# Decay products: two feature halves on different groups of 32 partitions, two PSUM banks a decay

### Which function is being tuned?

```python
for d in range(2):                                   # direction; GATE_RANK = 16, D_KEY = 1024
    z = a_lr[..., d * GATE_RANK:(d + 1) * GATE_RANK] @ w_decay_up[d] + b_decay_up[d]
    log_decay.append(_heads(jax.nn.log_sigmoid(z.astype(jnp.float32)) / GATE_NORM, HEAD_K))
...
cum = jnp.cumsum(log_a, axis=3)                      # in chunks of 64 tokens
q_in, k_in = q * jnp.exp(cum - ref), k * jnp.exp(ref - cum)
scores = jnp.einsum('bhnid,bhnjd->bhnij', q_in, k_in)
q_inter, k_state = q * jnp.exp(cum), k * jnp.exp(last - cum)
```

### What does the change do?

The low-rank values and the decay weights are laid out four times instead of twice: both directions on partitions 0 to 63 and again on 64 to 127. The second feature half of a decay reads the second copy, and each half has a bank and a signal of its own. Bank 4 joins the turn while the latent heads run, and the two output banks are taken later in a head.

```diff
     def decay(d, h):                                   # TensorE
         num.event += 1
-        bk = banks.next()
-        wait_empty(bk)
         t.wait_ge(l["cg"], 16)
         t.wait_ge(num.alr.empty, num.alr.n)
-        for k in range(2):
-            f = (2 * h + k) * 128
-            done = t.matmul(bk.ap[:, k * 256:k * 256 + 256], m.cg("decay")[32 * d:32 * d + 32, f:f + 128],
-                            m.ALR[32 * d:32 * d + 32, :], start=True, stop=True, tile_position=(32 * d, 0))
-        done.then_inc(bk.full, 1)
+        bks = banks.next(), banks.next()
+        for bk in bks:
+            wait_empty(bk)
+        for k, bk in enumerate(bks):
+            f, r = (2 * h + k) * 128, 64 * k + 32 * d
+            t.matmul(bk.ap[:, 0:256], m.cg("decay")[r:r + 32, f:f + 128], m.ALR[r:r + 32, :], start=True, stop=True,
+                     tile_position=(r, 0)).then_inc(bk.full, 1)
...
     def heads_begin():                                 # TensorE, ScalarE and VectorE alike
-        banks.restrict(6, 7)
+        banks.restrict(4, 6, 7)
...
     def lat_head(h):                                   # on all three
-        st, ob = banks.take(5, signals=False), (banks.take(4), banks.take(5))
+        st = banks.take(5, signals=False)
...
+        ob = banks.take(4), banks.take(5)              # behind both directions
...
     def decay(e, d, h):                                # ScalarE
-        bk, z = banks.next(), m.Z[e % 2]
-        a.wait_ge(bk.full, bk.filled)
+        bks, z = (banks.next(), banks.next()), m.Z[e % 2]
         if e >= 2:
             a.wait_ge(s["kb"], e - 1)
-        for k in range(2):
-            x = a.activation(z[:, k * 256:k * 256 + 256], bk.ap[:, k * 256:k * 256 + 256], ACT.Identity,
-                             bias=m.par("b_decay", 8 * d + 2 * h + k))
-        x.then_inc(bk.empty, 1)
+        for k, bk in enumerate(bks):
+            a.wait_ge(bk.full, bk.filled)
+            a.activation(z[:, k * 256:k * 256 + 256], bk.ap[:, 0:256], ACT.Identity,
+                         bias=m.par("b_decay", 8 * d + 2 * h + k)).then_inc(bk.empty, 1)
...
-        bk, z = banks.next(), m.Z[e % 2]
-        v.wait_ge(bk.empty, bk.n)
+        z = m.Z[e % 2]                                 # VectorE
+        for bk in (banks.next(), banks.next()):
+            v.wait_ge(bk.empty, bk.n)
...
-    alr[:, 0:16] = w2[:, 6144:6160]                    # host layout, weights of the low-rank product
-    alr[:, 32:48] = w2[:, 6160:6176]
+    for r in (0, 64):
+        alr[:, r:r + 16] = w2[:, 6144:6160]
+        alr[:, r + 32:r + 48] = w2[:, 6160:6176]
...
-    dec[0:16] = a["w_decay_up_2"][0, 0]
-    dec[32:48] = a["w_decay_up_2"][0, 1]
+    for r in (0, 64):
+        dec[r:r + 16] = a["w_decay_up_2"][0, 0]
+        dec[r + 32:r + 48] = a["w_decay_up_2"][0, 1]
```

More of the change, by code:

```diff
@@ L1829, in lat_head @@
         yield
+        ob = banks.take(4), banks.take(5)
         a.wait_ge(ob[1].full, ob[1].filled)
@@ L2697, in lat_head @@
         banks.take(5, signals=False)
-        ob = banks.take(4), banks.take(5)
         q, kk = m.Q[:, h * 512:h * 512 + 512], m.K[:, h * 512:h * 512 + 512]
```

### Where does the old version spend its time?

How to read it: one execution, slowest core, us unless ns; L and a number is a source line. 1 busy time by engine, 2 the same in 40 slices (tenths; PEclk the granted TensorE clock), 3 DMA queues, 4 the chain that set the end, 5 groups by cost and what they waited for, 6 DMA issues and landing times.

```text
span 3023.7 us, 40090 instructions
## 1 busy us (share of the span) xinstructions
PE 2941.7 (97%) x16526; PEld 2545.6 (84%) x16526; DVE 2170.4 (72%) x2677; ACT 1454.5 (48%) x1941; POOL 8.5 (0%) x21
## 2 busy tenths in 40 slices
PE   8999999999999999998999999999999999999998
PEld 7888788888888888887887778888878888888886
DVE  5556767889899886789756656558888775555557
ACT  5445555544444444555444444544545444444444
POOL 0000000000000000000000000000000000000000
PEclk9999999999999999999999999999999999999999
DMA  6545234677677785577655445559646765555553
GB/s 251 194 168 195 98 140 151 233 263 260 257 264 265 288 316 208 183 273 273 257 185 181 167 163 190 192 216 344 226 160 251 280 249 183 193 183 193 185 191 112
DMA packets 107237, 648.61 MB, mean 215 GB/s; under 512 B 11920, under 2 KB 11920, under 8 KB 43440
## 3 DMA queue, kind: packets, MB, share of 16 engines
q1 hardware_dynamic: 99936, 621.86, 56.7%
q10 hardware_dynamic: 5184, 16.78, 1.4%
q0 software_dynamic: 1936, 7.41, 0.6%
HBM read 635.52 MB, written 10.49 MB: 214 GB/s over the span
## 4 chain that ended last, share of the span: by engine, by line
PE 91%; DVE 5%; ACT 2%; issue 1%; DMA 1%; SPq 0%; DVEq 0%; ACTq 0%
PE PS L513 50%; PE PS L518 26%; PE PS L554 3%; PE PS L556 3%; PE PS L561 3%; DVE RL L2036 1%; PE PS L791 1%; ACT RH L1194 1%; PE PS L1058 1%; PE PS L930 0%; PE PS L1045 0%; DMA RW<-in_w_ckv 0%; PE PS L976 0%; PE PS L582 0%; PE PS L693 0%
## 5 line engine op out<-in xcount | busy, mean ns | idle before, releaser
L2036 DVE TENSOR_TENSOR RL<-RW,RH 128x1024 fp32r<-128x1024 f32 x974 | 1177.9, 1222 | 544.7 <-ACT RH L1194 538.7
L1194 ACT ACTIVATE RH<-RW 128x1024 fp32r<-128x1024 f32 x974 | 1015.5, 1055 | 768.6 <-PE PS L518 652.0
L513 PE MATMUL PS<-A,RH 128*128 128x512 f32 x4544 | 1162.8, 398 | 35.0 <-ACT RH L1194 10.3
L513 PEld LDWEIGHTS PS<-A,RH 128*128 128x128 f32 x4544 | 827.1, 191 | 193.9 <-issue 37.8
L518 PEld LDWEIGHTS PS<-A,RL 128*128 128x128 f32 x4544 | 624.9, 192 | 45.4
L518 PE MATMUL PS<-A,RL 128*128 128x256 f32 x4544 | 637.9, 284 | 0.0
L513 PE MATMUL PS<-H,RH 128*128 128x512 f32 x2304 | 582.1, 395 | 1.2 <-ACT RH L1194 1.2
L513 PEld LDWEIGHTS PS<-H,RH 128*128 128x128 f32 x2304 | 416.2, 189 | 76.7 <-issue 1.4
L518 PEld LDWEIGHTS PS<-H,RL 128*128 128x128 f32 x2304 | 314.5, 190 | 22.7
L518 PE MATMUL PS<-H,RL 128*128 128x256 f32 x2304 | 321.3, 282 | 0.0
L1201 ACT ACTIVATE LT<-PS 128x512 f32<-128x512 f32 x232 | 138.2, 596 | 326.4 <-PE PS L518 326.3
(11 more groups left out here) (253 smaller groups left out, 1511.6 us busy)
## 6 DMA issues: line engine op xcount, KB each, us to landing
RW<-in_w_fin SPq DMA_DIRECT2D x88, 1024.0 KB, 4.8
G<-in_w_ada SPq DMA_DIRECT2D x160, 512.0 KB, 5.9
RW<-in_w_up SPq DMA_DIRECT2D x64, 1024.0 KB, 4.9
RW<-in_w_down SPq DMA_DIRECT2D x64, 1024.0 KB, 5.2
RW<-in_w_fout SPq DMA_DIRECT2D x44, 1024.0 KB, 4.7
RW<-in_w_v SPq DMA_DIRECT2D x32, 1024.0 KB, 4.9
RW<-in_w_bg SPq DMA_DIRECT2D x32, 1024.0 KB, 4.8
RW<-in_w_k SPq DMA_DIRECT2D x16, 1024.0 KB, 5.0
```

Source lines behind the costliest of these rows:

```text
L513: t.matmul(pair[mm][:, :], wh[:, k, mm * 128:mm * 128 + 128], x2(4 * c + k)[0], start=first and k == 0, stop=False, skip_group_check=True)
L1194: a.activation(m.high(x), m.slot(j)[:, x % 2 * HC:x % 2 * HC + HC], ACT.Copy).then_inc(s["hi"], 1)
L2036: v.tensor_tensor(m.low(x), m.slot(j)[:, x % 2 * HC:x % 2 * HC + HC], m.high(x).bitcast(F32), ALU.subtract).then_inc(s["lo"], 1)
```

### How fast was the old version?

| | |
|---|---|
| Median of three runs | 3023.03 us (3022.83 to 3024.53) |
| Profiled execution, its own time | 3025.02 us |
| Span of the profiled execution | 3023.7 us, mean granted clock 0.989 |
| TensorE matmul busy | 2941.7 us (97%) |
| TensorE weight load busy | 2545.6 us (84%) |
| VectorE busy | 2170.4 us (72%) |
| ScalarE busy | 1454.5 us (48%) |
| Chain that ended last | PE 91%, DVE 5%, ACT 2%, issue 1%, DMA 1% |

### What did the forecast say?

TensorE was taken to bound the kernel where the change acts; twelve decay places at 0.43 us each gave 5.2 us, so 3023.0 - 5.2 = 3017.8 us, predicted as 3018.0 us with a range of 3014.5 to 3022.5 us.

### Did it help?

New time over old: 0.9976, so close to no change.

The changed kernel takes 3016.33 us (median of nine runs, 3011.96 to 3020.14) against 3023.03 us: 6.7 us less, a ratio of 0.9976 with a 95% interval of 0.9966 to 0.9985. Both sets are faster by more than 0.2% in the median, and in both the interval reaches across that line. One run of the kernel before, 3248.07 us at a granted clock of 0.844, fell in a second, slower state of the chip and is left out of the ratios, means and clocks here.

What follows compares the result with a forecast made beforehand.

Steps and rivals of the forecast that it cites:

- The size of one place: At each of eight lone latent decays and four context pairs, TensorE was to be held 0.43 us less.
- TensorE's waits would move along with it: Between 1300 and 1860 us, waits begin when TensorE's earlier products end, so time saved ahead should reach the end.
- the turn over more banks brings no wait that counts: Bank 4 joining the turn adds no wait; transposes that may land in it wait for the same output anyway.
- 3023.0 - 5.2 = 3017.8 us: Whole kernel: time before less 5.2 us, from twelve decay places at 0.43 us each.
- well below 7 us: Limit on the whole gain, taken from the decay products' line being busy for 13.5 us in all.
- the likeliest case, within 0.2%: Whole kernel: a change of at most 0.2% (6.0 us), given chance 0.61, against 0.34 faster and 0.05 slower.

Runs made afterwards that it cites:

- the second set: The unedited change timed again, seven runs beside the follow-up experiments, against the kernel before: 3015.10 us against 3023.36 us, ratio 0.9972.

### Why was the prediction right in its mechanism and short in its sum?

**Main cause.** The two feature halves of a decay run side by side on TensorE once they sit on different groups of 32 partitions, as the two directions of a context pair did already. A lone decay (one direction of a latent head) holds TensorE for 0.63 us instead of 1.06, a context pair 0.64 instead of 1.07. Over eight lone decays and four pairs that is 5.1 us of the 6.7 us measured. With two banks per decay but both halves left on one group of partitions, the kernel took 3023.2 us against 3023.4 before: the groups are the cause, and the banks by themselves are neutral within the noise (3.3 us faster to 2.1 us slower). The Trainium skill says in "TensorE: Matmul & The Clock Gate", Part 3, that products with few contraction rows on distinct row groups run at the same time; the trace agrees, since all four instructions of a lone decay's two groups fit into 0.63 us. The second bank has its reason in the Trainium skill's "PSUM — Partial Sum Buffer", section "PSUM bank collisions raise a hardware error", which has writes from different row tiles into one bank at once raise a hardware error. No run here shows that; both halves in one bank on different groups was not tried for this reason.

**The size of one place was right.** The forecast took 0.43 us for each of twelve places from one comparison: a context pair, twice the instructions of a lone decay but in two groups, took no longer than the lone decay. Measured were 0.42 to 0.43 us at eleven of them and 0.40 us at one.

**That TensorE's waits would move along with it was right as far as the runs can tell**, though the trace of the changed kernel seems to say otherwise: the wait for the modulated latent input grew from 9.6 to 12.3 us. From the start of the first pair to the end of that wait took 121.2, 121.4, 121.5 and 122.5 us in four traces with short pairs, and 121.5, 122.2 and 124.7 us in three with pairs as before. It varies by more than the 1.7 us in question, and one trace against one cannot tell. A larger dose could: with the latent decays as in the change but the context products on two groups and issued twice, the pairs held TensorE 7.3 us longer than with the latent decays alone changed, that stretch took 129.5 us, the kernel 6.8 us longer, and the wait was 10.3 us. Time saved arrives too, as far as the noise lets one see: with the context pairs alone changed the mean was 1.5 us lower than before (standard error 0.6), where 1.7 us were due.

**That the turn over more banks brings no wait that counts was right**: 3023.2 us against 3023.4 us with the new banks and signals but both halves on one group.

**The step that failed is the sum, "3023.0 - 5.2 = 3017.8 us".** It holds only the time for which the decay products hold TensorE and leaves the granted clock where it was; for the same reason the 13.5 us for which all decay products kept TensorE busy did not bound the gain "well below 7 us". Measured were 6.7 us, and 8.3 us in the second set; the first interval (4.5 to 10.3 us) still holds 5.1 us, but the mean of all sixteen runs is 7.4 us below the kernel before, with a standard error of 0.8.

The mean granted clock rose from 0.9892 to 0.9902 (standard errors 0.0001 and 0.0003). Among the runs of one kernel a clock higher by 0.001 went with a time 1.5 us shorter (a line through 120 runs, each taken against the means of its kernel). So 0.0010 is worth an estimated 1.5 us, which with 5.1 us makes 6.6 us. In the trace it is a stretch at 1.2 GHz behind a 1.8 us wait in the second latent head, 8.23 us for instructions that took 6.55 us in the changed kernel. All four kernels in which a lone decay still took 1.06 to 1.07 us have a mean clock of 0.9892 to 0.9896; all three with 0.63 us have 0.9899 to 0.9903, the one with the long context pairs among them. So the clock goes with the latent decays, as a group of kernels against a group: the two kernels nearest each other, 0.9896 and 0.9899, differ by less than their noise. From the end of the wait for the modulated latent input to the end of the last wait of the latent heads took 429.7 to 431.2 us in the four traces with long decays, 425.5 us in the one with the latent decays alone changed, and 424.4 to 424.6 us in the other three with short ones; 3.4 us of that gap are the decays' own time. With the latent decays doubled to 1.07 us the median went back to 3021.8 us, near the 3022.4 us of the kernel with the context pairs alone changed, and the clock to 0.9896.

Why 0.42 us less at each latent decay goes with a higher clock is not settled. The latent heads have a wait of 1.8 us each, four in a run, and the clock fell behind one of them in the traces of the kernel before, of that with the banks alone and of that with the context pairs alone changed, behind two with the latent products doubled and, against the pattern, with the latent decays alone changed, and behind none in both traces of the change and in that with doubled context products. That which wait is hit depends on how far the waits are apart (a head is 0.84 us shorter) is an argument, not shown.

The measured 6.7 us lie inside the range, 1.7 us from its centre. Because of the missing term the likeliest case, within 0.2%, was missed by a little: 0.24% faster, with an interval from 0.15 to 0.34%.

### What carries over to other kernels?

Small products with 32 rows or fewer belong on different groups of partitions when they stand between large ones on a full TensorE: copy the operands to the free partitions in the host's layout, where that costs no transfer, and give every group its own bank, as here. Price it from one place in the trace where two groups already run side by side. Before calling a gain lost because a wait grew, enlarge the work ahead of that wait several times and look whether the time follows; two traces with equal work ahead of it differed by 3 us there. And compare the granted clock over many runs, since a kernel with short waits of TensorE can win or lose a few microseconds by it.

### What did the runs show of the hardware?

- Products on different groups do not merely overlap at their edges. In the kernel before, the program issues the four instructions of direction 0 and then the four of direction 1, yet two start at 1302.6 us and all eight end within 1.14 us; strictly in turn, at the 0.21 us that instructions of one group are apart, the last would begin after some 1.5 us. "TensorE: Matmul & The Clock Gate" in the Trainium skill, Part 3, has the start of products follow program order strictly; here the measurement decides, and it says that a product of another group can start ahead of ones issued before it. The instructions that start in the first 0.3 us, before, in the change, and with context products doubled:

```profile
L976 PE MATMUL PS<-ALR,G x2: 478/478/478, 1302.6 to 1302.6; 32*128 32x256 f32 x2
```

```profile
L977 PE MATMUL PS<-ALR,G x4: 478/478/478, 1301.2 to 1301.2; 32*128 32x256 f32 x4
```

```profile
L978 PE MATMUL PS<-ALR,G x1: 478/478/478, 1301.6 to 1301.6; 32*128 32x256 f32 x1
```

- This reach is limited. With four instructions of one group ahead, the other group starts at once; with eight ahead (context products issued twice) only one instruction starts at first, the other group joins 0.97 us later, and the sixteen take 2.89 us instead of the estimated 1.9 us of full overlap. What sets the limit is not shown. Products meant to run side by side should stand close together in the program.
- TensorE's clock can fall to 1.2 GHz for a few microseconds right behind a wait of only 1.83 us, but it does not do so each time: it fell at 1692 us in the kernel before, behind none of the other three equal waits of that trace, and not at the same place after the change. Busy time over 10 us around those three, with a granted clock of 1.00:

```profile
1603.00:1613.00 10.00, 8.17 (x28) 4.32 (x26) 1.68 (x3) 1.54 (x2) 0.00 (x0) 1.00 0.07 26
1777.00:1787.00 10.00, 8.17 (x27) 4.17 (x25) 1.43 (x2) 1.54 (x2) 0.00 (x0) 1.00 0.08 28
1852.00:1862.00 10.00, 8.17 (x24) 4.03 (x23) 1.23 (x1) 1.54 (x2) 0.00 (x0) 1.00 0.07 26
```
